# First convolution columns from PSUM, no state copies in the last block, other tail buffers, and a new order of loads and slots

### What is the reference?

```python
# D_MODEL 1024, SEQ 2048, BATCH 8 (one sequence a core), DEPTH 2: mixer A, then mixer B
def rms_norm(x, w):
    return x * lax.rsqrt(jnp.mean(x * x, axis=-1, keepdims=True) + RMS_EPS) * w

def chunked_sgu_mixer(h, w_in, ln_w, ln_b, w_s, b_s, w_out):      # A, width 2048
    u, v, g = jnp.split(h @ w_in, 3, axis=-1)
    u = jax.nn.gelu(u)
    v = layer_norm(jax.nn.gelu(v), ln_w, ln_b)
    v = v.reshape(B, S // 128, 128, 8, 256)
    s = jnp.einsum('gts,bnsgc->bntgc', jnp.tril(w_s), v) + b_s.T[None, None, :, :, None]
    y = u * s.reshape(B, S, 2048) * jax.nn.silu(g)
    return y @ w_out

def rglru_mixer(h, ...):                                          # B, width 1536, 12 heads
    xb, g = jnp.split(h @ w_in, 2, axis=-1)
    xp = jnp.pad(xb, ((0, 0), (3, 0), (0, 0)))
    xc = conv_b + sum(conv_w[k] * xp[:, k:k + S] for k in range(4))
    r = jax.nn.sigmoid(per_head(xc, gate_a_w) + gate_a_b)
    i = jax.nn.sigmoid(per_head(xc, gate_x_w) + gate_x_b)
    log_a = -8.0 * r * jax.nn.softplus(-lam)
    a = jnp.exp(log_a)
    bterm = jnp.sqrt(-jnp.expm1(2.0 * log_a)) * (i * xc)
    _, hseq = lax.associative_scan(_linear_combine, (a, bterm), axis=1)   # h = a h + b
    return (hseq * jax.nn.silu(g)) @ w_out

for layer in range(2):
    x = x + mixer[layer](rms_norm(x, norm_w[layer]))
return rms_norm(x, norm_f_w)
```

### Which lines change?

Convolution: the three first columns of a tile were computed by ScalarE like the others and then got the carried terms from a three-column add on VectorE after the taps. Now VectorE writes them ahead of the taps from PSUM, with the carried terms and the convolution bias (added into hc in carry) in one operation. In the last block the halo copies (ScalarE) and the copies of the scan's last column (VectorE), which nobody reads, are left out. In the tail XC and XCB have four buffers instead of two, THI six for five, AQ five for four, TG four for three. The final norm of the third output block moves from slots TAIL+5 to TAIL+9 to slots TAIL+10 to TAIL+17, and the closing part does all eight residuals ahead of the first scale. The first products of the output (HALF) cover 5 channel tiles instead of 6. Slots of tiles, outputs and norms change, and so does the order of calls in a slot on each engine. At the start the first weight loads wait for the first x tile, and the loads of a_w_s and a_b_s for the first weight chunk; the x loads of the next block wait for products of U and G. The packed weight layouts are now parametrised, with the same rows of 512 elements as before.

```diff
-X_K = ((7, 9, 11, 13, 16, 18, 21, 23, 26, 29, 32, 35),
-       (8, 9, 11, 13, 16, 18, 21, 23, 29, 31, 33, 35),
-       (7, 8, 10, 14, 17, 18, 21, 24, 27, 29, 31, 33))
+X_K = ((10, 12, 14, 16, 18, 20, 22, 24, 27, 29, 31, 33),
+       (7, 9, 10, 13, 16, 18, 21, 24, 27, 29, 31, 33),
+       (9, 10, 12, 13, 16, 18, 21, 24, 27, 29, 31, 33))
...
-GB_AT = tile_slots(2, pair=3)
-SQ_AT = by_slot((x_slot(m + 2 - m % 3) + 1 if m >= ALONE else x_slot(m | 1) + 3, m) for m in range(NB))
+GB_AT = tile_slots(3, pair=3)
+
+ROOTS = 3
+SQ_AT = by_slot((x_slot(m + ROOTS - 1 - m % ROOTS) + 1 if m >= ALONE else x_slot(m | 1) + 3, m) for m in range(NB))
 SCAN_AT = tile_slots(4, pair=4)
-Y_AT = tile_slots(5, pair=5)
-G_END = x_slot(NB - 1) + 6
-
-
-OB_K = (9, 11, 11, 12, 12, 13, 15, 15)
+Y_AT = tile_slots(5, pair=6)
+G_END = x_slot(NB - 1) + 8
+
+
+OB_K = (9, 10, 11, 12, 12, 13, 14, 15)
...
+HALF = 5
+PARTS = (HALF, 9, 10, 11, 12)
+PART_AT = by_slot((TAIL + (10, 11, 12, 12, 12, 13, 13, 14)[i], i) for i in range(8))
+
+FSQ_AT = by_slot((ob_slot(tb, 7) + 2 + j // 2 if tb < 2 else TAIL + (10, 11, 11, 11)[j], (tb, j))
+                 for tb in range(3) for j in range(4))
...
-NSQ_AT = norm_slots((25, 28, 29, 29), (0, 0, 0, 0), (-4, -3, 0, 0))
-NSC_AT = norm_slots((31, 32, 32, 32), (4, 5, 5, 6), (-2, -2, 0, 0))
-NT_AT = norm_slots((32, 33, 33, 34), (5, 5, 6, 6), (0, 0, 1, 1))
-
-NMS_AT = dict([(SLOTS * (tb + 1) + 0, ("B", tb, 0, 4)) for tb in range(3)]
+NSQ_AT = norm_slots((26, 29, 29, 29), (0, 1, 1, 1), (-4, -3, 0, 0))
+NSC_AT = norm_slots((31, 31, 32, 32), (3, 4, 6, 7), (-2, -1, 0, 1))
+NT_AT = norm_slots((32, 32, 33, 34), (5, 6, 6, 6), (0, 0, 1, 1))
+
+NMS_AT = dict([(SLOTS * (tb + 1) + 1, ("B", tb, 0, 4)) for tb in range(3)]
               + [(SLOTS * (tb - 1) + 29, ("A", tb, 0, 4)) for tb in range(1, 4)]
-              + [(SLOTS * 4 - 3, ("B", 3, 0, 2)), (SLOTS * 4, ("B", 3, 2, 2))])
+              + [(SLOTS * 4 - 3, ("B", 3, 0, 2)), (SLOTS * 4 + 0, ("B", 3, 2, 2))])
...
+WIN_AT = {34: 0, 44: 1, 51: 2, 54: 3}
+GATES_AT = 32
+
+FIRST_X = 0
+
+X_AFTER = (3, 5, 5, 7)
...
             outputs_of_B(g)
             transposes_at(g)
+            x_tiles(g)
             gates_at(g)
             g_tiles(g)
+
         else:
 
             units_of_A(g)
             x_tiles(g)
+            g_tiles(g)
             transposes_at(g)
-            g_tiles(g)
-            gates_at(g)
             outputs_of_B(g)
             outputs_of_A(g)
+            gates_at(g)
...
+    far = [Region(stg_at + 8192 * i + 6144).take("far%d" % i, [128, 512], F32) for i in range(4)]
+    U = Region(xa_at + 4 * 4096)
+    XC2 = [U.take("XC2_%d" % i, [128, 512], F32) for i in range(2)]
+    U = Region(wcT_at)
+    XCB2 = [U.take("XCB2_%d" % i, [128, 512], BF16) for i in range(2)]
...
+    def buf(m, few, more):
+        return few[m % len(few)] if m < ALONE else (few + more)[(m - ALONE) % len(few + more)]
+
+    def had(m, few, more):
+
+        if m < ALONE + len(few):
+            return m - len(few)
+        return None if m < ALONE + len(few + more) else m - len(few + more)
+
+    THI2, AT2, AQ2, TG2 = [TH[0]] + far[0:2], at2, GU + far[2:3], [TH[1]] + far[3:4]
+
+    def xc_buf(m):
+        return buf(m, XC, XC2)
+
+    def xcb_buf(m):
+        return buf(m, XCB, XCB2)
...
+        w.wait_ge(d_vw[0], 16)
...
+                    if s < 2:
+
+                        w.wait_ge(s_G, 16 * s + X_AFTER[j])
                     if s == 0:
                         transposed("A", 0, j)
                     elif s == 2:
...
                     load("A", s + 1, j)
             if s < 2:
...
-            if s == 0:
+            if s == 1:
...
+        w.wait_ge(d_x[FIRST_X], 16)
         for i in range(2):
             load_vw(i)
...
             if g >= 4 * SLOTS:
+
                 y_products(g)
-            inputs_by_root(g)
-            y_of_A(g)
-            squares(g)
-            if g < 4 * SLOTS:
+                inputs_by_root(g)
+                powers(g)
+                squares(g)
+                loads(g)
...
-        for part in ((HALF, 9), (9, 10), (10, 11), (11, 12)):
+        for part in zip(PARTS, PARTS[1:]):
...
-                if m >= 2:
-                    w.wait_ge(s_ix, m - 1)
-                    w.wait_ge(s_xcb, m - 1)
+                was = had(m, XC, XC2)
+                if was is None:
+
+                    w.wait_ge(d_out[3], 32)
+                elif was >= 0:
+                    w.wait_ge(s_ix, was + 1)
+                    w.wait_ge(s_xcb, was + 1)
                 else:
                     w.wait_ge(s_bias, 1)
                     w.wait_ge(s_kb, 1)
-                e.activation(out=XC[m % 2][:, :], in_=x_bank(m)[:, :], func=AF.Identity,
+                e.activation(out=xc_buf(m)[:, :], in_=x_bank(m)[:, :], func=AF.Identity,
                              scale=par[:, P_CW + 36 + c:P_CW + 37 + c],
                              bias=par[:, P_CB + c:P_CB + c + 1]).then_inc(s_xc, 1)
-                if tb >= 2:
-                    w.wait_ge(s_hca, tb - 1)
-                e.activation(out=halo[:, tb % 2, c, 0:3], in_=x_bank(m)[:, 509:512],
-                             func=AF.Copy).then_inc(s_halo, 1)
+                if m < ALONE:
+                    if tb >= 2:
+                        w.wait_ge(s_hca, tb - 1)
+                    e.activation(out=halo[:, tb % 2, c, 0:3], in_=x_bank(m)[:, 509:512],
+                                 func=AF.Copy).then_inc(s_halo, 1)
...
         def bf16_copies(g):
             for m in XCB_AT.get(g, ()):
-                w.wait_ge(s_cvh, m + 1)
-                if m >= 2:
-                    w.wait_ge(s_R, m - 1)
-                    w.wait_ge(s_I, m - 1)
-                e.activation(out=XCB[m % 2][:, :], in_=XC[m % 2][:, :], func=AF.Copy).then_inc(s_xcb, 1)
+                w.wait_ge(s_cv, m + 1)
+                was = had(m, XCB, XCB2)
+                if was is None:
+
+                    w.wait_ge(s_S, 64)
+                elif was >= 0:
+                    w.wait_ge(s_R, was + 1)
+                    w.wait_ge(s_I, was + 1)
+                e.activation(out=xcb_buf(m)[:, :], in_=xc_buf(m)[:, :], func=AF.Copy).then_inc(s_xcb, 1)
 
         def decays(g):
             for m in EXP_AT.get(g, ()):
...
             if g >= 4 * SLOTS:
 
                 norms(g)
-                final_squares(g)
                 first_taps(g)
                 gate_tanh(g)
+                decays(g)
                 g_tanh(g)
-                decays(g)
                 roots(g)
+                final_squares(g)
                 bf16_copies(g)
 
             else:
...
                 units_of_A(g)
                 decays(g)
                 first_taps(g)
+                g_tanh(g)
                 final_squares(g)
+                roots(g)
+                bf16_copies(g)
                 gate_tanh(g)
-                bf16_copies(g)
-                g_tanh(g)
-                roots(g)
 
         for j in range(4):
             final_sq(3, j)
...
                                    in1=nfw[:, :].rearrange("p (q n) -> p q n", q=4), op0=ALU.mult,
                                    op1=ALU.mult).then_inc(s_fin, 1)
 
+        conv_b = par[:, P_CB:P_CB + NCB].unsqueeze(2).broadcast_to([128, NCB, 3])
+
         def carry(tb):
             w.wait_ge(s_halo, tb * NCB)
             w.wait_ge(s_cvh, tb * NCB)
...
                             op=ALU.mult).then_inc(s_hcs, 1)
             e.tensor_tensor(out=hct[:, :, 2:3], in0=hl[:, :, 2:3], in1=tap(2, 1),
                             op=ALU.mult).then_inc(s_hct, 1)
-            w.wait_ge(s_hcs, tb * 3 - 1)
+            w.wait_ge(s_hcs, tb * 4 - 2)
+            e.tensor_tensor(out=hc[:, :, 0:3], in0=hc[:, :, 0:3], in1=conv_b, op=ALU.add).then_inc(s_hcs, 1)
+            w.wait_ge(s_hcs, tb * 4 - 1)
             e.tensor_tensor(out=hc[:, :, 0:2], in0=hc[:, :, 0:2], in1=hct[:, :, 0:2],
                             op=ALU.add).then_inc(s_hcs, 1)
-            w.wait_ge(s_hcs, tb * 3)
+            w.wait_ge(s_hcs, tb * 4)
             w.wait_ge(s_hct, tb)
             e.tensor_tensor(out=hc[:, :, 0:1], in0=hc[:, :, 0:1], in1=hct[:, :, 2:3],
                             op=ALU.add).then_inc(s_hca, 1)
...
             norm_ms("A", 0, j, 1)
         for j in range(4):
             norm_evac("A", 0, j)
+        w.wait_ge(s_z, 1)
+        e.tensor_tensor(out=hc[:, :, 0:3], in0=hc[:, :, 0:3], in1=conv_b, op=ALU.add).then_inc(s_hcb, 1)
 
         def units_of_A(g):
             s, k = g // SLOTS, g % SLOTS
...
                 if tb >= 1 and c == 0:
                     carry(tb)
                 w.wait_ge(s_xc, m + 1)
-                w.wait_ge(s_halo, m + 1)
+                if m < ALONE:
+                    w.wait_ge(s_halo, m + 1)
+
+                w.wait_ge(s_hcb, 1)
+                w.wait_ge(s_hca, tb)
+                e.scalar_tensor_tensor(out=xc_buf(m)[:, 0:3], in0=x_bank(m)[:, 0:3],
+                                       scalar=par[:, P_CW + 36 + c:P_CW + 37 + c], in1=hc[:, c, 0:3],
```

(109 more changed lines are left out.)

97 lines of the change are left out of this document (44 added, 53 removed).

### What did one profiled run look like?

The page is one execution under the profiler, slowest core; times in us unless marked ns, Lnnn a source line. Parts: engine busy times, 40 slices in busy tenths (PEclk is TensorE's granted clock), DMA queues, the critical chain, the costliest instruction groups (busy, mean ns, idle before and its releaser), DMA issues.

```text
span 914.7 us, 14987 instructions; the slowest of 8 cores (905.9 to 914.7 us)
## 1 busy us (share of the span) xinstructions
PE 792.8 (87%) x4716; PEld 459.7 (50%) x4716; DVE 596.2 (65%) x889; ACT 489.0 (53%) x767; POOL 367.0 (40%) x321
## 2 busy tenths in 40 slices
PE   1998999889899899999789899898887999976692
PEld 1443468434344576565334575465433468742361
DVE  1464552457977765655997864644699785577985
ACT  4232441477468637355568565452673665278752
POOL 4004441115566533024576434032474645015652
PEclk9898999999999999999999999999899999998997
DMA  9999999999747899775899989865959595400102
GB/s 181 162 178 206 145 152 212 169 158 201 110 69 109 124 178 175 165 115 68 121 227 151 137 157 166 171 90 67 166 112 205 83 184 70 71 1 23 70 2 92
DMA packets 103021, 119.79 MB, mean 131 GB/s; under 512 B 2464, under 2 KB 97568, under 8 KB 102944
## 3 DMA queue, kind: packets, MB, share of 16 engines
q0 software_dynamic: 78816, 79.43, 63.6%
q1 hardware_dynamic: 24128, 39.40, 14.4%
HBM read 183.57 MB, written 14.68 MB: 217 GB/s over the span
## 4 chain that ended last, share of the span: by engine, by line
PE 46%; DVE 22%; DMA 12%; issue 10%; ACT 6%; POOL 3%; DVEq 1%; another core or an unknown queue 0%; ACTq 0%; POOLq 0%; SPq 0%
PE ps L853 11%; PE ps L831 9%; PE ps L820 7%; PE ps L896 6%; DVE XC L1366 6%; PE ps L874 5%; PE ps L866 4%; DMA winB<-b_in 4%; DVE THI L1411 4%; DVE GU L1332 3%; DMA vw<-a_pk 2%; DVE TH L1328 2%; DMA x<-xa 2%; PE ps L806 2%; DMA stg<-a_pk 2%
## 5 line engine op out<-in xcount | busy, mean ns | idle before, releaser
L831 PE MATMUL ps<-hTA,stg 128*128 128x512 bf16 x1024 | 239.2, 387 | 25.6 <-DVE TH L1328 8.2
L831 PEld LDWEIGHTS ps<-hTA,stg 128*128 128x128 bf16 x1024 | 98.4, 99 | 147.1 <-issue 42.4
L1366 DVE SCALAR_TENSOR_TENSOR XC<-ps,par_sb,XC 128x511 f32<-128x511 f32 x144 | 107.6, 747 | 51.1 <-ACT halo L1115 40.5
L734 POOL TENSOR_TENSOR vn<-TH,GU 128x512 bf16<-128x512 f32 x64 | 90.2, 1409 | 121.8 <-DVE TH L1339 116.9
L853 PE MATMUL ps<-stg,vn 128*128 128x256 bf16 x1024 | 117.2, 275 | 7.1 <-POOL vn L734 4.3
L853 PEld LDWEIGHTS ps<-stg,vn 128*128 128x128 bf16 x1024 | 100.4, 98 | 24.0 <-issue 8.4
L866 PE MATMUL ps<-hTB,winB 128*128 128x512 bf16 x384 | 93.5, 388 | 11.3 <-DVE XC L1366 5.7
L874 PE MATMUL ps<-hTB,winB 128*128 128x512 bf16 x384 | 93.0, 395 | 1.2 <-DVE TG L1386 1.2
L647 POOL DMA_DIRECT2D stg<-a_pk x56 | 52.0, 931 | 85.8 <-PE ps L853 45.1
L748 POOL TENSOR_TENSOR AQ<-AT 128x512 f32<-128x512 f32 x42 | 46.4, 1122 | 91.3 <-ACT AT L1055 91.3
L1411 DVE TENSOR_TENSOR_SCAN THI<-AT,hstate,THI 128x512 f32<-128x512 f32 x46 | 74.8, 1626 | 4.0 <-POOL THI L717 3.4
(11 more groups left out here) (110 smaller groups left out, 1186.9 us busy)
## 6 DMA issues: line engine op xcount, KB each, us to landing
stg<-a_pk POOLq DMA_DIRECT2D x56, 1024.0 KB, 14.6
xa<-x SPq DMA_DIRECT2D x40, 512.0 KB, 9.3
stg<-b_out POOLq DMA_DIRECT2D x12, 768.0 KB, 10.0
x<-xa SPq DMA_DIRECT2D x12, 512.0 KB, 11.4
winB<-b_in POOLq DMA_DIRECT2D x4, 1536.0 KB, 34.9
out<-xa SPq DMA_DIRECT2D x12, 512.0 KB, 4.6
vw<-a_pk POOLq DMA_DIRECT2D x4, 1024.0 KB, 27.9
rt<-x SPq DMA_DIRECT2D x4, 512.0 KB, 9.6
```

The source lines that it names most:

```text
L734: e.tensor_tensor(out=vn[:, :, cc * 128:(cc + 1) * 128], in0=TH[cc % 2][:, :].rearrange("p (j t) -> p j t", j=4), in1=GU[cc % 2][:, :].rea ...
L831: ins = e.matmul(b[:, :], lhsT=wt[:, h, dk, n0:n0 + 128], rhs=hTA[:, dk, :], start=(dk == 0), stop=(dk == 7))
L1366: ins = e.scalar_tensor_tensor(out=XC[m % 2][:, sh:512], in0=x_bank(m)[:, 0:512 - sh], scalar=par[:, P_CW + t * 12 + c:P_CW + t * 12 + c + 1],
```

### How fast was the old version?

| | us |
|---|---|
| median of 3 runs | 913.93 |
| the runs | 910.26, 915.71, 913.93 |
| profiled execution, its own time | 916.25 |
| profiled execution, span of the slowest core (4) | 914.7 |
| spans of the eight cores | 905.9 to 914.7 |
| TensorE busy | 792.8 (87%) |
| VectorE busy | 596.2 (65%) |
| ScalarE busy | 489.0 (53%) |
| GpSimd busy | 367.0 (40%) |

### What was predicted before the run?

The prediction took TensorE as the bound until the last block and VectorE there. From 913.9 us it took 8 (tail), 2 (close) and 4 (middle), with loads at zero: 899.9, so 900 us, range 888 to 914.

### Did it help?

Run time went down by 3.5%.

The changed kernel takes 881.09 us (median of 4 runs, 878.17 to 885.25), the kernel before 913.98 us (910.26 to 915.71): ratio 0.9649, interval 0.9599 to 0.9699. That is 33 us less, where 14 us were forecast. Every median here is of all runs of a kernel; in some runs the cores of one die have a lower granted clock and take longer (the kernel before up to 1004.79 us), and the ratios and intervals leave those runs out.

What follows compares the result with a forecast made beforehand.

Steps and rivals of the forecast that it cites:

- the middle: Stages before the last block: TensorE-bound, so new slots only win back waits; 4 us from asking for gates last in a slot.
- The new order of calls: Within a middle slot: gates asked for last, winning back part of TensorE's 26.6 us of bf16-copy waits; 4 us.
- The tail's size: Last block: 8 us less in total, from dropped copies, later third-block scales and more buffers.
- its mechanism: Last block: VectorE is the limit, so work taken off it shortens the end nearly one for one.
- copies, scales and buffers: Last block: copies with gaps 3.6 us, later third-block scales 3.5 us, more XC and XCB buffers 1 us.
- The closing part: After the last scan: all eight residuals first let the second half's squares start earlier; 2 us.
- Loads at zero: Start and weight loads: gains and losses left open, counted as zero.
- the rival: Start and stages: TensorE waits some 10 us for late gate weights, later first tiles crowd stages; 920 us, slower 0.12.
- The other half: Stages: later first tiles crowd the second half of each stage; part of the 920 us case, slower 0.12.

### Why was the prediction wrong in size, and what it had right?

**The direction held, the size did not.** Forecast were 900 us in a range of 888 to 914; measured were 881.09 us against 913.98, ratio 0.9649. The gain was 33 us and not 14. Every ratio below is to the kernel before on the same chip.

**The main cause is the new slots of layer B's input tiles.** With nothing but these three rows of slots put back into the changed kernel the time was 910.13 us, ratio 0.9934: 26 of the 33 us were gone. Two waits explain part of that. In stage 1 (layer A on the second block of positions, with layer B on the first) the old slots ask for the fourth tile before the second piece of its weights has landed: with the first row alone put back TensorE waited 5.5 to 9.3 us for it on the eight cores (0 to 2.3 us with the new slots) and the kernel took 890.91 us. With all three rows back it also waited 2.1 to 5.4 us for the output weights of layer B (0 to 1.1 us with the new slots). About 19 us, the difference of the two ratios, come with the slots of stages 2 and 3. From the end of gating in stage 1 to that in stage 3 the kernel before needs 425.9 us, the changed one 404.8. In that stretch TensorE sits idle for 33.3 us before and 20.7 after, in small waits for VectorE, ScalarE and DMA, and is at its lower clock for 18.8 and 6.8 us; which tile's move gives which part was not separated.

**The step that failed: the middle was sized at 4 us.** The prediction said that slots in the middle could only win back waits, and then sized them by one row, TensorE's 26.6 us of waits for the bf16 copy; on the slowest core 19.4 of them lie in the last block. The changed kernel is 28.0 us ahead when the last block begins. 7.2 of these us are won before the first V product of stage 1, where the prediction counted zero. The old loads put back do not lose them (that product is evicted at 158.0 us with them and at 157.6 with only the old tail, on one chip), and what gives them was not separated. The other 20.8 us lie in the middle, and two things were left out there. First, TensorE's idle time of every cause counts: between the first V product of stage 1 and the last block it sat idle for 51.8 us (median of the cores), and 36.2 us after the change. Second, idle time costs more than itself. With the old slot tables put back, eight matmuls took 3.57 us after a wait of 7.07 us, where they take 1.89; the granted clock was 0.50 for them and 1.00 before the wait (1.2 and 2.4 GHz). The Trainium skill says in "TensorE: Matmul & The Clock Gate", section "What's actually happening", that the clock gate follows how busy the engine has been; the trace agrees, with the clock at 0.50 behind those 7.07 us. In the same middle stretch the time at the lower clock fell from 23.9 to 13.7 us. At half the clock that is an estimated 5 us of work time, and with 15.6 us less idle time it makes up the 20.8.

**The parts of the change are not additive.** Put into the kernel before by themselves, the new slots gave ratio 0.9867, 12 us. Taken out of the changed kernel they cost 30 us (ratio 0.9977, 915.39 us). With the old slots everything else together, the tail included, brings 0.2 per cent; with the new ones 2.2, which is about the sum of what order, loads and tail cost when put back singly. The prediction added terms as if each stood alone. Why the old slots go worse with the new orders and loads is shown for one place: the wait for layer B's input weights in stage 1 is 4.7 to 7.7 us with them, against 0 to 4.3 us in the kernel before. The rest of the reason is open.

**The new order of calls was given all of the middle's 4 us, and is worth about that.** With the old order alone put back the kernel took 893.14 us, ratio 0.9721, which is 6.6 us above the change's with overlapping intervals; it reached the last block 3.2 us later than the kernel with only the tail put back, on the same chip. So the order was worth something, but it wasn't what mattered.

**The tail's size was right, its mechanism in part.** Forecast were 8 us for copies, scales and buffers. With the old tail put back the time was 896.96 us, ratio 0.9767: 10.8 us. In the traces before and after, 8.5 us are gained from the first tail tile to the end. From the first to the last tile ScalarE's first taps span 67.9 us instead of 79.6. In the later tiles the gain lies in VectorE's queue as predicted: a tile took 7.0 us with a scale of 1.74 us and a copy of 0.15 us in it, and 6.2 us without them, and from the seventh tile's taps to the twelfth's it is 30.5 us instead of 37.5. But the prediction took VectorE as the limit of the whole tail, and from the taps of the fifth tile to those of the seventh it was busy for 11.0 us of 15.6. There it waited 3.1 to 4.6 us for ScalarE, which ran the four squares of the third block, 1.04 to 1.06 us each, ahead of the next first taps. The change moves the squares as well, a term that the prediction didn't have, and these two tiles take 10.9 us. How the whole is shared between copies, scales and buffers was not measured, nor was the new first-column operation by itself; it takes 0.21 us where the add took 0.16.

**The closing part was wrong.** All eight residuals ahead of the means were to give 2 us. From the last scan to the end it was 19.5 us before and 19.8 after (medians). The eight residuals did close up, 4.86 us from the first to the end of the last instead of 7.71. But the third block's scales now stand there: VectorE ran three of them right behind the last scan, 4.66 us in a row, and the first residual had to queue behind them. It started 2.2 us after the last gated product instead of 0.6. That product, beside the scales, took 2.10 us instead of 1.26, and the last scale ended 6.4 us after the last residual instead of 5.7.

**Loads at zero: right, and so was half of the rival.** Issuing the spatial weights of layer A (called gate weights in the prediction) after the first weight chunk makes TensorE wait 5.9 us for them, as was feared, but with the new loads it also begins 5 us earlier. With all the old loads put back the kernel took 889.60 us, ratio 0.9676, and reached the last block at 766.9 us against 767.2 with only the tail put back. The other half, that later first tiles crowd the stages and cost time, did not come: in stage 1, where the first tile moves from slot 7 to 10, the old slots alone cost 7 us (890.91 us, ratio 0.9727).

### What carries over to other kernels?

When TensorE is busy nearly nine tenths of the time and the rest is scattered over a dozen causes, size a reordering by the engine's whole idle time in the stage and by its time at the lower clock, not by the largest row that names a wait. Look first for consumers placed ahead of their weights: the later slots of stage 1 were worth 7 us here. In a stage bound by one engine, look too for the places where it waits for a second one, as for ScalarE's squares in the tail. And judge slots, order and loads together, since a schedule for one order can lose with another: the same tables were worth 12 us in the old kernel and 30 in the new.

### What did the runs show of the hardware that was not expected?

A wait's price at the clock was larger than expected: after 7.07 us of waiting eight 128x512 matmuls took 3.57 us instead of 1.89 (granted clock 0.50), and after 4.27 us of waiting twenty-four 128x256 ones took 4.17 instead of 2.78 (0.65 on the mean). A piece of layer B's input weights, 1536 KB for three tiles, took 35.8 to 40.4 us from issue to landing on the slowest core of the changed kernel, with other loads in flight, and 26.8 to 39.5 us on that of the kernel before.
